# Griffin mixer with a hierarchical MoE on one core: the output projection feature-major, logits from un-normalised sums, one routing pass, early expert slots

## The chip, the core and the metric

The kernel runs on 1 core of one Trainium2 chip. The metric is the device time of one execution in microseconds (us), lower is better. The kernel before took 1117.38 us, the median of 3 runs that lay between 1115.88 and 1118.61.

## What is computed

One layer on T = 520 tokens of 1024 features in float32: a prompt of 512 tokens, and 8 sample tokens that continue from a cache of 128 keys and values and a recurrent state.

```python
u = x @ w_in + b_in        # split into lru_x, lru_y, q, k, v, gate_lru, gate_attn
rec = rg_lru(causal_conv4(lru_x)) * gelu(lru_y)
att = window_attention(q, k, v, sinks)     # window 128, 16 heads, 4 kv heads of 64
merged = sigmoid(gate_lru) * (rec @ w_lru_out) + sigmoid(gate_attn) * (att @ w_attn_out)
x1 = layer_norm(ALPHA * x + merged @ w_o, ln1_g, ln1_b)
g  = argmax(x1 @ w_group + b_group)                       # 1 of 4 groups
e1, e2 = top_2(x1 @ w_router + b_router within group g)   # of its 8 experts
ff = sum over e of weight_e * (silu(x1 @ w_gate[e]) * (x1 @ w_up[e])) @ w_down[e]
y  = layer_norm(ALPHA * x1 + ff, ln2_g, ln2_b)
```

The 32 experts have 2 + 2 + 2 MB of weights each. The last 128 keys and values, the last convolution inputs and the recurrent state are outputs too.

## The kernel before

It is written instruction by instruction, with a stream for each engine and semaphores between them.

**The mixer** runs feature-major: 60 tiles, each of 128 output features by all 520 tokens, in the order of the table TILES (L59): "lx" (the branch with convolution and scan), "k", "v", "q", "ly", then four "gl" (gates) and four "lo" (products with w_lru_out) twice, then "ga" and "ao" (with w_attn_out) likewise. A float32 product is made of three passes with rounded parts, hi by hi, hi by lo and lo by hi (passes, L758): 48 products of 260 columns in a tile. SP loads the raw weights two tiles at a time into a ring of three (half_chunk, L403), ACT makes the high part (w_hi, L1157), DVE the low one (L1447). All other steps of the mixer stand between the tiles, where the table AFTER (_place, L79) puts them, and each engine goes through the same list STEPS (L114).

**Attention** is done in 8 units (2 groups of heads by 4 blocks of 128 queries): scores on PE (L835, in two halves by "par"), exponentials on ACT, normalisation on DVE, transposes of the probabilities (probs_t, L858), product with v (attend, L878). The keys lie in kz, twice, each time with one half of its 128 rows set to zero, so that a product over 128 rows picks one kv head of two. For the sample tokens the cache is loaded by POOL's queue (L626 to L629), into cK and into cV, whose row 0 takes the new value; it is transposed (cache_t, L889) and used at the steps "ss", "st" and "sp" (sample_pv, L919). DVE's first copy of transposed probabilities waits for these loads and for the stores of the keys and values (L1587).

**Output projection, first norm, router** run token-major. w_o is split whole in advance (wo_hi L1213, wo_lo L1491). mix (L965) makes 240 products of 512 columns for the five token tiles, the 8 sample tokens first (ORDER). For each tile DVE adds the residual, takes the statistics and scales (stats1 L1749, scale1), PE transposes the normalised rows (x1_t) and makes the logits. choose (L1800) picks groups and experts, for tiles 0 to 2 (EARLY) while PE is still at work and for the last two (LATE) behind it; then follow ranks and slot tables (L1856 to L1920). SP stores the rows of x1, from which POOL gathers (fetch, L678).

**Experts**: 64 token slots for each of the 32. PE transposes the gathered block, DVE copies it (copy_xt, L1923), gate and up products (gate_up, L1052), transposes, SiLU, down product (L1093), scaled rows, which POOL scatters by adding. The weights come in 96 chunks of 2 MB through a ring of nine slots (chunk L452, next_chunks L512), which reuses the memory of the mixer; SP fills it from the merge on, slot by slot as that memory comes free. At the end x1 is read back (xr2, L534), added to the two scattered halves and normalised (stats2, scale2, finish), and POOL adds the bias of some tiles (L751).

## Time and profile before

| what | before |
|---|---|
| median of 3 runs, us | 1117.38 |
| span of the profiled execution, us | 1115.6 |
| PE busy / weight loads | 936.1 us (84%) / 631.1 us (57%) |
| DVE / ACT / POOL busy | 403.5 / 267.6 / 120.9 us |
| moved by DMA | 268.84 MB, mean 241 GB/s |
| chain that ended last | PE 50%, DMA 27%, DVE 10% |

The page has the span of its execution, 1115.6 us, from the first instruction to the last; no other time of that execution is given, and the three runs stand 0.3 to 3.0 us above it. Instructions are named by line, engine, operation and tile (out<-in). Times in the rows are us from the span's start, and the bracket at a row's end gives the idle time of the engine before it and what released it. The chain of waits is followed back from the last instruction, so it shows at each moment what work the end depended on. "PE is busy" includes matmuls that run at a lower granted clock.

### The profile page before, as it was taken

The page shows a single profiled execution, that of the slowest core. Times are in us where ns is not written, and L with a number is a line of the kernel's source. Part 1 is how long each engine was busy: PE and PEld are TensorE (multiplying, and loading weights), DVE is VectorE, ACT ScalarE, POOL GpSimd, SP SyncE. Part 2 cuts the span into 40 slices and gives each one's busy share as a digit, 9 for nine tenths or more (in the row PEclk, how much of TensorE's full clock was granted, in tenths as well). Part 3 has the DMA queues.
Part 4 walks back from the last instruction along what each step waited for, and adds up shares of the span by engine and source line. Part 5 has one row for each costly group of instructions (what it writes and reads, how often), then busy time and mean ns, then how long its engine had stood idle before and what let it go on. Part 6 is the DMA issues. An engine that isn't in the chain of part 4 may idle for free.

```text
span 1115.6 us, 14382 instructions
## 1 busy us (share of the span) xinstructions
PE 936.1 (84%) x5619; PEld 631.1 (57%) x5619; DVE 403.5 (36%) x874; ACT 267.6 (24%) x508; POOL 120.9 (11%) x195
## 2 busy tenths in 40 slices
PE   7999952999999999999927998888887887887844
PEld 6999952888999998978823333322222222222311
DVE  4765831776564545265561111010110011001126
ACT  3556430444344342311110111100110011011111
POOL 3000401000000000000012122011111111110003
PEclk8999985999999999999957999999999999989986
DMA  9233440211122142723494899999999999999962
GB/s 290 76 77 76 127 96 21 75 42 52 62 77 76 55 135 77 195 100 137 176 416 179 336 422 420 422 421 424 422 422 421 423 424 423 420 422 423 422 243 112
DMA packets 87896, 268.84 MB, mean 241 GB/s; under 512 B 32657, under 2 KB 59405, under 8 KB 67330
## 3 DMA queue, kind: packets, MB, share of 16 engines
q1 hardware_dynamic: 77602, 254.89, 58.8%
q0 software_dynamic: 10240, 13.21, 3.6%
q8 instruction: 37, 0.61, 0.2%
q14 instruction: 17, 0.14, 0.0%
HBM read 263.17 MB, written 15.16 MB: 249 GB/s over the span
## 4 chain that ended last, share of the span: by engine, by line
PE 50%; DMA 27%; DVE 10%; SPq 4%; another core or an unknown queue 3%; ACT 3%; issue 2%; POOLq 0%; POOL 0%; DVEq 0%; ACTq 0%
DMA slot<-in_w_up 26%; PE ps L764 25%; PE ps L1066 7%; PE ps L1093 5%; PE ps L981 5%; SPq L459 4%; PE ps L851 2%; PE ps L805 1%; PE ps L885 1%; DVE rawL L1450 1%; PE ps L875 1%; DVE hL L1536 1%; PE ps L1049 1%; PE ps L1001 1%
## 5 line engine op out<-in xcount | busy, mean ns | idle before, releaser
L1066 PE MATMUL ps<-slot,xt 128*64 128x512 f32 x512 | 248.3, 634 | 71.5 <-DMA slot<-in_w_up 70.5
L1067 PE MATMUL ps<-slot,xt 128*64 128x512 f32 x512 | 248.6, 635 | 0.0
L1066 PEld LDWEIGHTS ps<-slot,xt 128*64 128x64 f32 x512 | 69.3, 144 | 222.1 <-issue 152.8
L764 PE MATMUL ps<-xTh,wh 128*128 128x260 f32 x704 | 149.4, 294 | 1.5 <-DVE rawL L1450 1.5
L764 PE MATMUL ps<-xTl,wh 128*128 128x260 f32 x704 | 144.0, 287 | 0.0
L764 PE MATMUL ps<-xTh,rawL 128*128 128x260 f32 x704 | 144.0, 286 | 0.0
L1928 DVE COPY xt<-ps 128x512 f32<-128x512 f32 x32 | 22.1, 692 | 295.8 <-PE ps L1049 295.8
L1093 PE MATMUL ps<-slot,hT 128*64 128x512 f32 x512 | 116.9, 598 | 1.4 <-DVE hT L1938 1.4
L764 PEld LDWEIGHTS ps<-xTh,wh 128*128 128x128 f32 x704 | 112.4, 194 | 2.8 <-issue 1.8
L764 PEld LDWEIGHTS ps<-xTl,wh 128*128 128x128 f32 x704 | 111.5, 194 | 0.0
L764 PEld LDWEIGHTS ps<-xTh,rawL 128*128 128x128 f32 x704 | 110.9, 193 | 0.0
L1450 DVE TENSOR_TENSOR rawL<-raw,wh 128x1024 fp32r<-128x1024 f32 x60 | 73.0, 1221 | 71.2 <-ACT wh L1162 70.8
L1366 ACT ACTIVATE gu<-ps 128x512 f32<-128x512 f32 x32 | 19.1, 597 | 327.6 <-PE ps L1067 327.6
L686 POOL DMA_INDIRECT ff_half<-ys,idD x32 | 32.8, 1024 | 379.8 <-ACT ys L1374 379.8
L1162 ACT ACTIVATE wh<-raw 128x1024 fp32r<-128x1024 f32 x60 | 62.9, 1051 | 41.0 <-PE ps L764 20.1
L1067 PEld LDWEIGHTS ps<-slot,xt 128*64 128x64 f32 x512 | 69.3, 144 | 0.0
L1093 PEld LDWEIGHTS ps<-slot,hT 128*64 128x64 f32 x512 | 34.0, 136 | 60.6 <-issue 55.4
L1934 DVE TENSOR_TENSOR sgm<-sgm,ps 128x256 f32<-128x256 f32 x32 | 13.5, 421 | 134.2 <-ACT sgm L1381 134.2
L1374 ACT ACTIVATE ys<-ps,tabW 128x512 f32<-128x512 f32 x32 | 22.0, 687 | 120.2 <-PE ps L1093 120.2
L875 PE MATMUL ps<-ident,sS 128*128 128x128 f32 x112 | 15.4, 279 | 37.1 <-DVE pT L1600 34.4
L1254 ACT ACTIVATE sS<-sS,nm 128x256 f32<-128x256 f32 (+1 forms) x64 | 30.1, 471 | 53.0 <-DVE es L1575 53.0
L680 POOL DMA_INDIRECT xg<-x_half,idG x32 | 33.6, 1050 | 27.7 <-POOL idG L694 26.9
(314 smaller groups left out, 1210.2 us busy)
## 6 DMA issues: line engine op xcount, KB each, us to landing
slot<-in_w_down SPq DMA_DIRECT2D x32, 2048.0 KB, 28.7
slot<-in_w_gate SPq DMA_DIRECT2D x64, 1024.0 KB, 27.8
slot<-in_w_up SPq DMA_DIRECT2D x64, 1024.0 KB, 32.4
raw<-in_w_in SPq DMA_DIRECT2D x18, 1024.0 KB, 5.1
raw<-in_w_in SPq DMA_DIRECT2D x16, 256.0 KB, 4.5
raw<-in_w_lru_out SPq DMA_DIRECT2D x4, 1024.0 KB, 5.1
raw<-in_w_attn_out SPq DMA_DIRECT2D x16, 256.0 KB, 4.6
wo_raw<-in_w_o SPq DMA_DIRECT2D x4, 1024.0 KB, 8.6
```

The source lines that it names most:

```text
L459: sp.dma_start(dst[:, 4 * n:4 * n + 4, :].rearrange("p j f -> p (j f)"), src).then_inc(signal, 16)
L680: pool.indirect_dma_start(out=dst[:, :], out_offset=None, in_=x1_half, in_offset=bass.IndirectOffsetOnAxis(ap=index[:, 0:1], axis=0), boun ...
L686: pool.indirect_dma_start(out=ff_half, out_offset=bass.IndirectOffsetOnAxis(ap=index[:, 0:1], axis=0), in_=src[:, :], in_offset=None, boun ...
L764: last = mm(out_of[:, a, 0:HT], w[:, k, :], x[:, k, a * HT:(a + 1) * HT], start=(k == 0 and n == 0), stop=(k == KT - 1 and n == 2))
L875: last = nc.tensor.transpose(bank[to][:, h * P:(h + 1) * P], sS[par][:, h, kt * P:(kt + 1) * P], ident[:, :])
L981: last = mm(out[0:ROWS[n], h, :], x[:, k, cols], w[:, h * 512:(h + 1) * 512], start=(k == 0 and p == 0), stop=(k == KT - 1 and p == 2))
L1066: mm(out[0:CAP, :], tokens, w[:, q, :], start=start, stop=stop)
L1067: last = mm(out[CAP:P, :], tokens, w[:, 4 + q, :], start=start, stop=stop)
L1093: last = mm(out[a * CAP:(a + 1) * CAP, :], h[:, q, :], w_down[:, 2 * q + a, :], start=(q == 0), stop=(q == 3))
L1162: sc.activation(whi(t), wcol(t, raw), ACT.Copy).then_inc(s_hi, 1)
L1254: sc.activation(sS[par][:, h, lo:256], sS[par][:, h, lo:256], ACT.Exp, bias=nm[:, par, h:h + 1], accum_out=dn[:, par, h:h + 1]).then_inc(s ...
L1450: v.tensor_tensor(wcol(t, rawL), wcol(t, raw), whi(t).bitcast(F32), ALU.subtract).then_inc(s_lo, 1)
```

## The change

- **Output projection.** Eight more tiles, "wo", run feature-major behind the last "ao" tile, with their weights on the path of the others. The merged input is written to mgH and mgL. The residual x = xTh + xTl is made by POOL in zT, and DVE evicts a "wo" tile as zT = 2 ALPHA zT + product (the merged input is doubled, hence 4 EPS).
- **Logits from sums.** The router's weights times the norm's gain (wrG), and their column sums (s1c), are made between the tiles (router_weights). PE multiplies zT by wrG behind each "wo" tile, and DVE applies each row's mean and root afterwards.
- **Norm.** PE transposes zT, ACT copies it to zn, DVE takes the statistics of five full row tiles, ACT takes one root and scales the rows. Gain and bias aren't applied there: copy_xt does it on the gathered block (g8, b8), and DVE on x1 at the end, before the second norm. POOL's queue stores x1.
- **Routing.** choose runs once, for all tiles.
- **Scores.** The keys lie once in kT. Four products of 64 rows a call alternate between the halves of the array and between two banks. A call covers other heads than before (hh in place of par).
- **Cache.** cV is loaded with all 128 rows and its row 0 overwritten after that. The wait for it, and for the stores of keys and values, stands at the first "lo" tile.
- **Expert slots.** With the memory laid out anew, SP loads six of the nine slots while the projection runs, in another order.

Cut to its core:

```diff
+         + [("wo", i) for i in range(8)])
...
-for _k in range(KT):
-    _place(FIRST["ga"] + 11 + _k // 2, ("wo", _k))
-EARLY, LATE = slice(0, 3), slice(3, TT)
+_place(FIRST["ga"] + 9, ("lw", 0))
+_place(FIRST["ga"] + 11, ("lw", 1))
+_place(FIRST["ga"] + 13, ("lw", 2))
+for _k in range(KT - 1):
+    _place(FIRST["wo"] + 1 + _k, ("lg", _k))
+ALL = slice(0, TT)
...
# SP, in the loop over half_chunk(hc), and behind it
                 if hc == 24:
-                    sp.wait_ge(s_proj, FIRST["lo"] + 12)
+                    chunk(2, 1, 1)
+                    sp.wait_ge(s_rec, 8)
...
+                if hc == 32:
+                    sp.wait_ge(s_zx, 8)
+                    chunk(0, 0, 0)
+                    chunk(1, 0, 0)
+                    sp.wait_ge(s_mg, 8)
+                    chunk(2, 0, 0)
+            chunk(0, 1, 1)
+            chunk(1, 1, 1)
...
+            sp.wait_ge(s_proj, NT)
             chunk(0, 2, 2)
             chunk(1, 2, 2)
+            sp.wait_ge(s_zt, TT)
+            sp.wait_ge(s_lg, 1)
             chunk(2, 2, 2)
...
-            for dst, src in ((ln2G, A["ln2_g"]), (ln2B, A["ln2_b"])):
+            for dst, src in ((lnG, A["ln1_g"]), (lnB, A["ln1_b"]), (ln2G, A["ln2_g"]), (ln2B, A["ln2_b"])):
...
# POOL
-            pool.dma_start(cV[1:P, :, :], A["cache_v"][:, 1:WIN, :, :].rearrange("b w k d -> w b (k d)")).then_inc(s_cv_ld, 16)
-            pool.dma_start(cV[0:1, :, :], snew[:, 256:512]).then_inc(s_cv_ld, 16)
+            pool.dma_start(cV[:, :, :], A["cache_v"].rearrange("b w k d -> w b (k d)")).then_inc(s_cv_ld, 16)
...
+            pool.wait_ge(s_cv_ld, 16)
+            pool.dma_start(cV[0:1, :, :], snew[:, 256:512]).then_inc(s_cv_ld, 16)
             pool.wait_ge(s_oc_out, 16 * 9)
             gp.memset(qz[:, :, :], 0.0).then_inc(s_qz, 1)
...
+            pool.wait_ge(s_pv, NUNIT)
+            for i in range(8):
+                if i == 3:
+                    pool.wait_ge(s_mg, 8)
+                gp.tensor_tensor(zT[:, i, :], xTh[:, i, :].bitcast(F32), xTl[:, i, :].bitcast(F32), ALU.add).then_inc(s_zx, 1)
...
# PE, scores
-                for h in range(GRP):
-                    last = mm(pair[2][:, h // 2, (h % 2) * 256 + lo:(h % 2) * 256 + 256], qT[:, 4 * p2 + h, n * P:(n + 1) * P],
-                              kz[:, p2, par, (n - 1) * P + lo:(n + 1) * P], start=True, stop=True)
+                for h2 in range(2):
+                    for par in range(2):
+                        half = slice(par * HD, (par + 1) * HD)
+                        last = mm(pair[2][:, par, h2 * 256 + lo:h2 * 256 + 256], qT[half, 4 * p2 + 2 * hh + h2, n * P:(n + 1) * P],
+                                  kT[half, p2, (n - 1) * P + lo:(n + 1) * P], start=True, stop=True)
...
+            def logits(k):
+                for m in range(TT):
+                    last = mm(bank[6][:, m * NL:(m + 1) * NL], zT[:, k, cols(m)], wrG[:, k, :],
+                              start=(k == 0 and m == 0), stop=(k == KT - 1 and m == TT - 1), skip_group_check=True)
...
# DVE, probs_t
-                if u == 0:
-                    dve.wait_ge(s_kv_out, 64)
-                    dve.wait_ge(s_cv_ld, 32)
...
# DVE, first "lo" tile, and the "wo" tiles
+                        dve.wait_ge(s_kv_out, 64)
+                        dve.wait_ge(s_cv_ld, 32)
...
+                elif kind == "wo":
+                    v.scalar_tensor_tensor(out=halves(zT[:, i, :]), in0=halves(zT[:, i, :]), scalar=2.0 * ALPHA,
+                                           in1=pair[t % 2][:, :, 0:HT], op0=ALU.mult, op1=ALU.add).then_inc(s_evd, 1)
...
# DVE, copy_xt
-                v.tensor_copy(xt[j][:, :], bank[0]).then_inc(s_xte, 1)
+                v.tensor_tensor(by_slot(xt[j][:, :]), by_slot(bank[0]), per_slot(g8), ALU.mult).then_inc(s_xte, 1)
+                dve.wait_ge(s_xte, 2 * e + 1)
+                v.tensor_tensor(by_slot(xt[j][:, :]), by_slot(xt[j][:, :]), per_slot(b8), ALU.add).then_inc(s_xte, 1)
...
# DVE, before the second norm
+            for m, n in enumerate(ORDER):
+                r = ROWS[n]
+                link(v.tensor_tensor(xr2[n][0:r, :], xr2[n][0:r, :], lnG[0:r, :], ALU.mult))
+                v.tensor_tensor(xr2[n][0:r, :], xr2[n][0:r, :], lnB[0:r, :], ALU.add).then_inc(s_xw, 1)
```

How the order on the engines changes, at three places. First DVE at the first attention unit (sS are the probabilities, pT their transposes, rawL the low part of a weight tile). Before:

```order
L1585 TENSOR_SCALAR sS_101<-sS_101,dn 128x128 x3
L1600 COPY pT<-ps 128x256 [waits cache_v_loaded,kv_stored,probs_T]
L1450 TENSOR_TENSOR rawL_87<-raw_84,wh_90 128x8x128 [waits w_hi]
L1600 COPY pT<-ps 128x256 [waits cache_v_loaded,kv_stored,probs_T]
L1450 TENSOR_TENSOR rawL_87<-raw_84,wh_91 128x8x128 [waits w_hi]
L1668 TENSOR_SCALAR y_122<-y_122 128x520 [waits tile_read_by_act]
```

And now:

```order
L1542 TENSOR_SCALAR sS_102<-sS_102,dn 128x128 x3
L1555 COPY pT<-ps 128x256 [waits probs_T]
L1411 TENSOR_TENSOR rawL_88<-raw_85,wh_91 128x8x128 [waits w_hi]
L1555 COPY pT<-ps 128x256 [waits probs_T]
L1411 TENSOR_TENSOR rawL_88<-raw_85,wh_92 128x8x128 [waits w_hi]
L1621 TENSOR_SCALAR y_123<-y_123 128x520 [waits tile_read_by_act]
```

The order is the same, and the two waits for the cache and the stores are gone from the copies.

Second, PE at the end of the output projection. Before, the products of the fifth token tile (woH, woL by mgH, mgL) have logits (wr) and transposes (ident) of other tiles between them:

```order
L981 MATMUL ps<-woL_127,mgH 128x512 x2
L981 MATMUL ps<-woH,mgL 128x512 x2
L1001 MATMUL ps<-wr,x1T_136 8x36 [waits x1_T_copied]
L1001 MATMUL ps<-wr,x1T_136 8x36 x7
L992 MATMUL ps<-ident,x_135 128x128 [waits x1_T_copied,x1_ready]
L992 MATMUL ps<-ident,x_135 128x128 x7
L981 MATMUL ps<-woH,mgH 128x512 [waits ln_stats]
L981 MATMUL ps<-woH,mgH 128x512
L981 MATMUL ps<-woL_126,mgH 128x512 x2
L981 MATMUL ps<-woH,mgL 128x512 x2
```

Now the last "wo" tile is followed by the logits of sums and by all transposes:

```order
L766 MATMUL ps<-mgL,wh_92 128x260 x2
L766 MATMUL ps<-mgH,rawL_86 128x260 x2
L951 MATMUL ps<-wrG,zT 128x36 [waits tile_read_by_dve]
L951 MATMUL ps<-wrG,zT 128x36 x4
L990 MATMUL ps<-ident,zT 128x128 x7
L990 MATMUL ps<-ident,zT 128x128 [waits tile_read_by_dve]
L990 MATMUL ps<-ident,zT 128x128 x6
L990 MATMUL ps<-ident,zT 128x128 [waits tile_read_by_dve]
...
L951 MATMUL ps<-wrG,zT 128x36 [waits tile_read_by_dve]
...
L990 MATMUL ps<-ident,zT 128x128 [waits z_copied]
```

Nothing normalised is waited for here any more, and the logits' last set stands behind three tiles of transposes.

Third, DVE between the last projection product and the choice (st and mv are the statistics, lgG and lgE the logits of groups and experts). Before, the last token tile:

```order
L1757 SCALAR_TENSOR_TENSOR z_132<-xre_130,ps 128x1024 [waits token_tile_loaded3,sum_ready,dve_order]
L1744 BN_STATS st_140<-z_132 128x6 [waits dve_order]
L1746 BN_STATS st_140<-z_132 128x6
L1747 BN_AGGR mv<-st_140 128x2 [waits dve_order]
L1766 SCALAR_TENSOR_TENSOR z_132<-z_132,mv,lnG 128x1024 [waits ln_stats,ln1_loaded]
L1769 RECIPROCAL mv<-mv 128x1 [waits ln_root,dve_order]
L1773 SCALAR_TENSOR_TENSOR x_134<-z_132,mv,lnB 128x1024 [waits x1_T,x1_stored0,dve_order]
L1780 TENSOR_TENSOR lgG<-ps,rb 128x4 [waits router_constants,logits]
L1781 TENSOR_TENSOR lgE<-ps,rb 128x32
L1780 TENSOR_TENSOR lgG<-ps,rb 128x4 [waits router_constants,logits]
L1781 TENSOR_TENSOR lgE<-ps,rb 128x32
L1804 TENSOR_REDUCE w_154<-lgG 128x2 [waits logits_kept]
```

Now:

```order
L1652 SCALAR_TENSOR_TENSOR zT<-zT,ps 128x520 [waits residual_placed,tile_projected] x4
L1720 BN_STATS st_137<-zn_124 128x6 [waits z_copied]
L1722 BN_STATS st_137<-zn_124 128x6
L1723 BN_AGGR mv<-st_137 128x2 [waits dve_order]
...
L1723 BN_AGGR mv<-st_137 128x2 [waits dve_order]
L1773 RECIPROCAL mv<-mv 128x5 [waits ln_root]
L1774 SCALAR_TENSOR_TENSOR nb<-mv 128x5 [waits dve_order]
L1783 TENSOR_TENSOR lt<-s1c,nb 128x180 [waits logits,ln_factors]
L1784 TENSOR_TENSOR lg<-ps,mv 128x180 [waits dve_order]
L1786 TENSOR_TENSOR lt<-lt,s1c 128x180 [waits dve_order]
L1787 TENSOR_TENSOR lgG<-lg,lt 128x20 [waits dve_order]
L1788 TENSOR_TENSOR lgE<-lg,lt 128x160 [waits dve_order]
L1745 TENSOR_REDUCE w_154<-lgG 128x5 [waits router_constants,dve_order]
```

The residual, the gain and the bias are gone from here; the statistics of all five tiles stand together, and five instructions turn the sums into logits. Behind them the choice has rows of 160 elements where it had 96 and 64.

## Rows read from the trace of the kernel before

**Rows 1.** The page's 40 slices of the span: PE, and what DMA moved.

```profile
PE   7999952999999999999927998888887887887844
...
GB/s 290 76 77 76 127 96 21 75 42 52 62 77 76 55 135 77 195 100 137 176 416 179 336 422 420 422 421 424 422 422 421 423 424 423 420 422 423 422 243 112
```

**Rows 2.** Timeline of DVE, 185 to 190 (start, us, ..., idle before, releaser).

```profile
189.03 0.42 DVE L1600 COPY pT<-ps 128x256 f32<-128x256 f32 x1 [36.29 <-DMA cV<-snew]
```

**Rows 3.** Timeline of PE, 188 to 192, and chain of waits, 180 to 210.

```profile
189.60 1.09 PE L875 MATMUL ps<-ident,sS 128*128 128x128 f32 x4 [34.37 <-DVE pT L1600]
...
190.69 7.13 PE ps L764 x48
...
199.80 5.74 PE ps L764 x48
```

**Rows 4.** DMA issues: KB of each, us from issue to landing.

```profile
cK<-in_cache_k POOLq DMA_DIRECT2D x1, 1024.0 KB, 8.8
...
cV<-in_cache_v POOLq DMA_DIRECT2D x1, 1016.0 KB, 23.7
...
cV<-snew POOLq DMA_DIRECT2D x1, 8.0 KB, 53.6
```

**Rows 5.** Chain of waits, 260 to 420, line L851: first and last of twelve.

```profile
268.93 1.73 PE ps L851 x8
...
397.41 1.93 PE ps L851 x8
```

**Rows 6.** Timeline of PE, 1050 to 1075: one expert's down product.

```profile
1064.33 3.60 PE L1093 MATMUL ps<-slot,hT 128*64 128x512 f32 x16
```

**Rows 7.** Chain of waits, 488 to 600.

```profile
491.07 22.25 PE ps L981 x96
...
538.06 1.71 PE ps L1001 x16
...
595.54 1.12 PE ps L1066
```

**Rows 8.** Timeline of ACT, 500 to 570.

```profile
505.04 1.28 ACT L1335 ACT_TABLE_LOAD   x1 [26.45 <-DVE mv L1747]
...
563.35 1.02 ACT L1342 ACTIVATE x1T<-ps 128x1024 f32<-128x1024 f32 x1 [4.65 <-PE ps L992]
```

**Rows 9.** Timeline of DVE, 555 to 580.

```profile
556.85 0.69 DVE L1744 BATCH_NORM_STATS2 st<-z 128x6 f32<-128x512 f32 x1
...
558.17 0.21 DVE L1747 BATCH_NORM_AGGREGATE mv<-st 128x2 f32<-128x12 f32 x1
...
568.38 0.16 DVE L1804 TENSOR_REDUCE w<-lgG 128x2 f32<-128x8 f32 x1
...
570.93 0.22 DVE L1790 TENSOR_REDUCE w<-esel 128x2 f32<-128x64 f32 x1
...
574.70 0.17 DVE L1849 TENSOR_REDUCE w<-g 128x5 f32<-128x20 f32 x1
```

**Rows 10.** Windows: busy us of five engines; then clock, DMA share, GB/s.

```profile
610.00:620.00 10.00, 10.00 (x50) 3.70 (x48) 1.53 (x3) 1.65 (x3) 0.77 (x1) 1.00 0.49 172
620.00:630.00 10.00, 10.00 (x50) 3.69 (x46) 0.69 (x1) 1.01 (x2) 1.72 (x4) 1.00 0.99 414
```

**Rows 11.** Groups of instructions: busy us, mean ns of one, idle before.

```profile
L1928 DVE COPY xt<-ps 128x512 f32<-128x512 f32 x32 | 22.1, 692 | 295.8 <-PE ps L1049 295.8
...
L751 POOL TENSOR_TENSOR yout<-z,ln2B 8x1024 f32<-8x1024 f32 x1 | 2.3, 2343 | 14.7 <-DVE z L1996 14.7
```

**Rows 12.** Timeline of DVE, 1078 to 1095.

```profile
1080.20 1.21 DVE L1978 TENSOR_TENSOR f<-f,f 8x1024 f32<-8x1024 f32 x1 [10.26 <-DMA f<-ff_half]
...
1092.74 1.22 DVE L1980 SCALAR_TENSOR_TENSOR z<-xr,ps 128x1024 f32<-128x1024 f32 x1 [2.00 <-PE ps L1144]
```

**Rows 13.** Timelines of POOL, 190 to 200, and DVE, 215 to 222.

```profile
194.25 0.54 POOL L637 MEMSET qz<- 128x512 f32 x1 [1.42 <-DMA out_conv_sample<-oc]
...
219.55 0.88 DVE L1626 COPY qz<-qT 64x32 f32<-64x32 f32 x4
```

538 lines of the change are left out of this document (234 added, 304 removed).

## The prediction

> **What bounds the kernel now.** I read the page's time slices first. PE is busy almost everywhere up to slice 22, and from slice 23 on the DMA engines move some 422 GB/s, until the last two slices [rows 1]. So there are three stages: projections and attention, bound by PE; a stretch around the first norm and the routing, where a chain of small steps sets the time; and the expert stage, which waits for 201 MB of expert weights. I then read the waits, which show one hole in the first stage: DVE sits 36.29 us before it copies the first transposed probabilities at 189.03, released by the DMA cV<-snew [rows 2]. PE is idle 34.37 us before 189.60 for it, and then runs its next tile at a lower clock, 7.13 us where such a tile otherwise takes 5.74 [rows 3]. The DMA answers say why that transfer is late: the load of cV from 127 partitions and the one-row store behind it on POOL's queue land 23.7 and 53.6 us after their issue, while cK, the same form with 128 partitions, takes 8.8 us [rows 4]. Last I read the chain of waits, for the attention scores, the output projection and the routing.
>
> **The change, part by part** (the sum is made against the span of 1115.6; the median of the runs is 1.8 above it).
>
> *The wait for the cache.* DVE's copy of unit 0 no longer waits for kv_stored and cache_v_loaded; the wait stands at the first "lo" tile, 13 tiles later. cV is loaded with all 128 partitions, and the new row is written behind it. PE gets back 34.4 us of idle time, and 1.4 us of the tile at the lower clock (7.13 - 5.74). What is late next? PE's transposes of the second half need DVE's 0.42 us copy, and the tile behind them has its weights already: it follows without a gap [rows 3]. I find nothing that is late by more than 1 us. **-35.8.** Bounds: -25, if the queue stays slow and the sample part then waits (below), and -37.
>
> *The scores.* Each call had four products of 128 contraction rows, half of them zeros; now there are four of 64 rows, in pairs on the two halves of the array that write different banks. Between 260 and 420, where PE never idles, twelve such calls lie on the chain, ten with 256 columns at 1.73 to 1.93 us and two with 128 at half of that, 20.3 us in all; rows 5 are the first and the last [rows 5]. The trace has no product with 64 contraction rows. From below: it costs what it cost (0). From above: two run at once, half the time (-10.1). The nearest row is the expert's down product, where pairs share the array by output columns: 16 products of 512 columns in 3.60 us, 0.225 us each [rows 6], against 0.216 for 256 columns in rows 5. So there, too, pairs run at twice the rate, and I take **-10.1**. The Trainium skill ("TensorEngine Tiling (Array Packing)", Key Properties) says that a change of the tiling mode drains TensorE, which speaks against 16 such short calls between full tiles; no row prices the drain, and by the rule at its worst the sum would be that of the first rival.
> The other changes here (k written by one ACT instruction and not two, no zeroing of kz, two copies less into kS) lie beside PE's work: 0.
>
> *Output projection.* Before, from the end of the last "ao" tile (491.07) to the first gate product (595.54) there are 104.5 us. They start with 240 products of 512 columns, 0.232 us each (96 in 22.25) [rows 7]. Now there are 8 tiles of 5.75 us, 46.0, and between them six sets of logits, each 10 records at 0.107 (16 in 1.71 [rows 7]), 6.4: the last tile ends at 52.4. Behind it come a seventh set (1.1) and 16 transposes (some 1.8) until the first row tile of sums is whole: 55.3. ACT copies it in 1.02 [rows 8], then DVE takes statistics of five tiles at 1.55 each (556.85 to 558.38 [rows 9]), 7.75; ACT's copies and PE's other transposes hide beside them: 64.1. The root now has to load ACT's table behind the last statistics, 1.28 [rows 8], and itself takes 0.3; reciprocal and factor 0.4: 66.2. The logits from sums are five DVE instructions of up to 180 elements, 1.6: 67.8. Then the choice for all five tiles. For two tiles it took from 568.38 to 574.70, 6.3, of which 0.35 is one odd instruction; one takes 0.16 at 8 elements and 0.22 at 64 [rows 9], so each of the 16 wide ones, now at 160, gains 0.1, together 1.6: 7.6. The four instructions on token numbers, beside PE's work before, are now on the path, 0.8: 76.2. From there to the first gate product all is as before: 595.54 - 574.70 = 20.8; and the block's copy gets a second DVE instruction, 0.7 like its first [rows 11]. In all 97.7 for 104.5: **-6.8**. Bounds: -11 (the choice grows less, the table load hides) and -1 (PE at half clock in the transposes, ACT's scaling of the rows in front of the routing's exponentials).
> Beside this: POOL's eight sums x = hi + lo, each about half of a 2.34 us addition [rows 11]. Three are made before; the other five start when the merge is done and take 6 us, while tile 3 of the new ones is read 23 us later. SP's loads of expert 0 wait for them, and the weights of the last two tiles queue behind 6 MB of them, 15 us at 420 GB/s; they are needed some 20 us after. Both are covered. The stores of x1 move to POOL's queue and to the end; the clearing of xg waits for them, but ends some 10 us ahead of the tables.
>
> *Expert slots.* Six of nine slots are filled while the projection runs; I cost this at nothing. In the trace before, the first experts find their weights too: the DMA share falls to 0.49 at 610 to 620, because the next load waits for the first expert's down product, and is 0.99 from 620 on [rows 10]. That point moves with the first gate product, 24 us behind it, in both kernels. What follows is bytes: 6.3 MB of weights and 0.5 of rows an expert at 422 GB/s, 16 us, against 56 records of PE at 50 in 10 us [rows 10], 11.2. So the doubled copy (1.4 us, behind which lie 3.6 of PE's down product) is covered by 4 us or more in each expert. Its cover gone, it would cost up to 0.7 each.
>
> *The end.* Gain and bias of the first norm are now put on x1 before it is added: ten DVE instructions of 1.22 (as [rows 12]), 12.5 us, after the rows are loaded, behind four broadcast loads and not two (1 MB more, 2.5 us). DVE was idle for 10.26 us before 1080.20 [rows 12]. The rows seem to be there at 1073 now, so 1075; DVE is done at 1087.5, 7 late; two tiles later it had 2.00 us of idle time [rows 12], so **+4.5** to the end. Bounds: +0.3 (the work starts at 1070) and +7.
>
> Sum: -35.8 - 10.1 - 6.8 + 4.5 = -48.2. 1115.6 - 48.2 = 1067.4 by the span, **1069 by the median**.
>
> **The rivals.**
> 1. *The halves don't overlap.* Then rows 5 stay as they are: 1079. For it: no row with 64 contraction rows, and the drain of the page named above. Against: rows 6.
> 2. *The hole comes back in part.* The sample part needs cK, cV and the cleared qz, which POOL reaches only behind its stores. It cleared qz at 194.25, and DVE filled it at 219.55 [rows 13]; with everything 36 us earlier DVE wants it at 183.5. If the queue stays as slow as before, DVE stalls there for 11: 1080. Against: cK's 8.8 us for 128 partitions. The Trainium skill ("DMA: Bandwidth & Descriptors", the section on why a DMA increments its semaphore by 16) says that 127 partitions can put a transfer on one engine, with exceptions on this queue; by it the new load would be as quick as cK's. That agrees with rows 4.
> 3. *The early slots pay.* If the ring were not full when the first expert starts, six or seven chunks of 5 us would leave the critical stage, up to 30 us: 1039. Against: rows 10.
> 4. *Slower than before.* The two DVE products of a block, read through a fourfold pattern with a repeated factor, could hold PE's next gate product. PE gives them 4.3 us (down product and transposes), and the bytes another 4. Only over 8.3 us for the pair would the experts slow down, and at 9.8 (1.5 x 32) all 48 us would be gone; at 11 us the time is 1155. The present copy takes 0.69 [rows 11], so it would need instructions seven times as long.
>
> **How the numbers follow.** Forecast 0.62; rival 1 alone 0.16; rival 2 alone 0.11; both 0.04 (1090); rival 3 0.04; rival 4 0.03. About 0.2% (2 us) is what a measurement here can tell from none. All but rival 4 are far faster: 0.96 faster, 0.01 same, 0.03 slower. The bounds of the middle terms add up to some 9 us either way around 1069, and with rivals 1 and 2 taken in, the range is 1058 to 1085.
>
> **What would show it.** No DVE wait on cV above a few us, PE busy through 155 to 190, and the first "ly" tile at 5.74. Score calls of 0.9 us with 256 columns. 97 to 98 us from the last "ao" tile to the first gate product, 52 of them to the last "wo" tile, with a table load between statistics and root. DMA idle before the first expert, then 422 GB/s from 24 us behind it. Ten DVE instructions on x1 that end some 7 us after the last scattered rows could be read. Wrong would be: another wait of tens of us in the sample part, PE waiting for DVE's block copy, or the first expert less than 90 or more than 105 us behind the last "ao" tile.

## The result, and the profile after

The changed kernel takes 1088.14 us (median of 4 runs, 1086.75 to 1089.44), beside it the kernel before 1117.62: a ratio of 0.9741 with a 95% interval of 0.9727 to 0.9754. It is faster, as forecast, but by 29.5 us and not by 48, and lies 3 us above the range. Its profiled execution has a span of 1085.0 and took 1086.75, 1.8 us more, and it is the fastest of the four. The kernel before has the same 1.8 us in every later run, so its span of 1115.6 belongs to an execution near its median. By the two spans the difference is -30.6, where the sum of the prediction said -48.2.

The span falls into five stages. The marks are starts or ends of PE's products in the two profiled executions (their times before and after in brackets):

| stage | before | after | difference | forecast |
|---|---|---|---|---|
| start to the first score call (134.56; 137.24) | 134.56 | 137.24 | +2.7 | 0 |
| to the sample tokens' scores (220.69; 186.11) | 86.13 | 48.87 | -37.3 | -35.8 |
| to the end of the last "ao" tile (491.07; 451.59) | 270.38 | 265.48 | -4.9 | -10.1 |
| to the first gate product (595.54; 555.15) | 104.47 | 103.56 | -0.9 | -6.8 |
| to the end (1115.6; 1085.0) | 520.06 | 529.85 | +9.8 | +4.5 |

Only the second stage came out as forecast. The page's slices of the changed kernel answer to [rows 1]; each column stands for 27.1 us:

```profile
PE   5999999899999999989079987887778788888742
...
GB/s 294 83 45 82 195 84 80 39 47 71 79 79 61 141 80 117 79 367 124 246 131 312 417 422 424 419 421 423 424 420 422 423 423 422 421 424 423 399 189 79
```

The hole in slices 6 and 7 is gone. In slice 18 (461 to 488) DMA moves 367 GB/s, and PE has an 8 among nines: there stands the output projection. In slice 20 PE's digit is 0, which is the stretch of statistics and routing.

The DMA answers, in the place of [rows 4]:

```profile
cK<-in_cache_k POOLq DMA_DIRECT2D x1, 1024.0 KB, 8.7
cV<-in_cache_v POOLq DMA_DIRECT2D x1, 1024.0 KB, 10.7
...
cV<-snew POOLq DMA_DIRECT2D x1, 8.0 KB, 4.0
```

cV now lands as quickly as cK. The chain of waits between 230 and 262, in the place of [rows 5]:

```profile
235.12 1.06 PE ps L856 x8
236.18 5.94 PE ps L766 x48
...
251.88 5.77 PE ps L766 x48
```

A score call with 256 columns takes 1.06 us, a little more than half of 1.73 to 1.93. The tile behind it takes 5.94, where a tile behind something else takes 5.77.

The stage that failed most plainly is the output projection. The chain of waits from the last "ao" tile on:

```profile
454.33 8.28 POOL zT L642 x5
...
465.09 19.15 DMA raw<-in_w_o
...
484.26 1.06 ACT wh L1147
...
486.50 0.70 DVE zT L1652
...
488.54 7.37 PE ps L766 x48
...
510.68 1.68 PE ps L990 x15
...
555.15 1.12 PE ps L1051
```

and the timelines of PE and DVE at the same place:

```profile
487.24 1.30 PE L951 MATMUL ps<-wrG,zT 128*128 128x36 f32 x10 [3.53 <-DVE zT L1652]
```

```profile
485.35 1.22 DVE L1411 TENSOR_TENSOR rawL<-raw,wh 128x1024 fp32r<-128x1024 f32 x1 [14.64 <-ACT wh L1147]
```

POOL's five sums take 8.28 us (1.66 each, where I put 1.2), SP then issues the first chunks of expert 0, and only behind them the weights of "wo" tiles 6 and 7, which land 19.15 us later. ACT waits for them, DVE's low part waits for ACT, and DVE's eviction of tile 3 stands behind it in DVE's order; PE's logits wait for that eviction. So PE is idle for 3.53 us and does the next tile at the lower clock in 7.37. From the last product (509.6) on, the rest is as forecast: 45.5 us to the first gate product, where the steps of the prediction gave 45.3 (97.7 less 52.4).

At the end, DVE's timeline, in the place of [rows 12]:

```profile
1037.63 1.21 DVE L1917 TENSOR_TENSOR xr<-xr,lnG 8x1024 f32<-8x1024 f32 x1 [6.91 <-DMA xr<-x_half]
...
1048.44 1.22 DVE L1918 TENSOR_TENSOR xr<-xr,lnB 128x1024 f32<-128x1024 f32 x1
1049.65 1.21 DVE L1945 TENSOR_TENSOR f<-f,f 8x1024 f32<-8x1024 f32 x1
```

The rows of x1 land at 1037.6, the ten instructions follow, and the first sum of scattered rows starts at 1049.65: 494.5 us behind the first gate product, where it was 484.7 before.

### The profile page after: what moved, and what is told of

Its sections match the earlier page's. It is cut to its first block, busy times and chain, and to the rows that moved or that the text cites. A ratio compares the mean times of both kernels' runs of the same rounds, so it can differ in the third digit from the quotient of the medians.

```text
span 1085.0 us, 14679 instructions
## 1 busy us (share of the span) xinstructions
PE 913.7 (84%) x5765; PEld 623.9 (58%) x5765; DVE 424.3 (39%) x879; ACT 268.5 (25%) x503; POOL 128.5 (12%) x205
## 4 chain that ended last, share of the span: by engine, by line
PE 50%; DMA 29%; DVE 10%; SPq 6%; ACT 2%; issue 2%; POOL 1%; DVEq 0%; POOLq 0%; ACTq 0%
PE ps L766 29%; DMA slot<-in_w_up 24%; PE ps L1051 8%; PE ps L1078 4%; SPq L477 4%; DMA xr<-x_half 2%; DMA raw<-in_w_o 2%; PE ps L808 1%; PE ps L890 1%; PE ps L856 1%; PE ps L880 1%; PE ps L1034 1%; DMA vec<-in_ln_b 1%; DVE hL L1492 1%; POOL zT L642 1%
## 5 line engine op out<-in xcount | busy, mean ns | idle before, releaser
L1051 PE MATMUL ps<-slot,xt 128*64 128x512 f32 x512 | 242.2, 620 | 79.3 <-DMA slot<-in_w_up 77.0
L1052 PE MATMUL ps<-slot,xt 128*64 128x512 f32 x512 | 242.5, 621 | 0.0
L1051 PEld LDWEIGHTS ps<-slot,xt 128*64 128x64 f32 x512 | 67.9, 142 | 225.8 <-issue 147.7
L1884 DVE TENSOR_TENSOR xt<-ps,g 128x512 f32<-128x512 f32 x32 | 22.1, 692 | 297.1 <-PE ps L1034 297.1
L1411 DVE TENSOR_TENSOR rawL<-raw,wh 128x1024 fp32r<-128x1024 f32 x68 | 84.1, 1241 | 86.9 <-ACT wh L1147 86.5
L1147 ACT ACTIVATE wh<-raw 128x1024 fp32r<-128x1024 f32 x68 | 71.3, 1052 | 79.5 <-PE ps L766 43.4
L1052 PEld LDWEIGHTS ps<-slot,xt 128*64 128x64 f32 x512 | 67.9, 141 | 0.0
L642 POOL TENSOR_TENSOR zT<-xTh,xTl 128x520 f32<-128x520 f32 x8 | 13.1, 1661 | 276.6 <-PE ps L890 207.7
```

Source lines behind the costliest of these rows:

```text
L642: gp.tensor_tensor(zT[:, i, :], xTh[:, i, :].bitcast(F32), xTl[:, i, :].bitcast(F32), ALU.add).then_inc(s_zx, 1)
L1051: mm(out[0:CAP, :], tokens, w[:, q, :], start=start, stop=stop)
L1052: last = mm(out[CAP:P, :], tokens, w[:, 4 + q, :], start=start, stop=stop)
L1147: sc.activation(whi(t), wcol(t, raw), ACT.Copy).then_inc(s_hi, 1)
L1411: v.tensor_tensor(wcol(t, rawL), wcol(t, raw), whi(t).bitcast(F32), ALU.subtract).then_inc(s_lo, 1)
L1884: v.tensor_tensor(by_slot(xt[j][:, :]), by_slot(bank[0]), per_slot(g8), ALU.mult).then_inc(s_xte, 1)
```

## The experiments

Thirteen kernels ran. Each is given with its edit, what was expected and what came out; times are medians of 4 runs, and the ratio to the kernel before is taken from runs on the same chip. A difference in us, where nothing else is said, is to the changed kernel's 1088.1. It compares different chips, on which the kernel before had medians of 1116.1 to 1118.1, so it holds to some 2 us only: the run with w_o ahead, for one, is 5.6 us below the changed kernel by the medians and 7.0 by the ratios.

### One part alone in the kernel before: cV with 128 rows

```diff
-pool.dma_start(cV[1:P, :, :], cache_v[:, 1:WIN] ...); pool.dma_start(cV[0:1, :, :], snew[:, 256:512])
+pool.dma_start(cV[:, :, :], cache_v ...)
 ...                                     # the outputs of the convolution
+pool.wait_ge(s_cv_ld, 16); pool.dma_start(cV[0:1, :, :], snew[:, 256:512])
```

> The kernel before with one part of the change alone: cV is loaded with all 128 partitions, and its row 0 overwritten behind the outputs of the convolution. The wait at unit 0 stays where it was. Theory: the form with 127 partitions was the whole of the hole, and that the wait was moved brought nothing by itself, since the loads land some 15 us before DVE comes to it. So the time falls by 36 to 37 us, 1117.5 to about 1081, below the whole change's 1088. Rival: the wait's place matters too, because the stores or the row land late; then DVE still waits several us at unit 0 and the gain is under 32.

1080.94 us, ratio 0.9675 (0.9659 to 0.9691): -35.7 from the kernel before on that chip, and 7 us **below** the whole change. cV lands 10.7 us after its issue, and DVE's copy at unit 0 has no idle time before it:

```profile
152.03 0.42 DVE L1601 COPY pT<-ps 128x256 f32<-128x256 f32 x1
```

The theory holds. This one edit gives more than the whole change, so everything else in it costs 7 us in sum. (That the wait alone be moved wasn't tried: in the kernel before, snew lies under pT, and the wait protects it.)

### 127 rows in the changed kernel

```diff
-pool.dma_start(cV[:, :, :], cache_v ...)
+pool.dma_start(cV[1:P, :, :], cache_v[:, 1:WIN] ...)
```

> The changed kernel with cV loaded from 127 partitions as before, and the new row stored behind it; the wait stays at the first lo tile. Theory: it was the form with 127 partitions that made the transfer take over 50 us (128 partitions: 10.7 us from issue to landing), and POOL's queue stood still behind it, so the clearing of qz comes at about 195 as before and DVE, which reaches it at 184, waits 11 us there with PE behind it: +11 us, 1099 (my rival 2). Rival: it was the order on the queue (the row store ahead of the outputs of the convolution) and not the form; then cV lands in about 11 us and the time stays at 1088.

1104.26 us, ratio 0.9887 (0.9871 to 0.9904): +16.1, more than expected. The load takes 63.6 us, and POOL's queue stands still behind it:

```profile
cV<-in_cache_v POOLq DMA_DIRECT2D x1, 1016.0 KB, 63.6
```

```profile
195.65 3.06 POOL L626 DMA_DIRECT2D out_conv_sample<-oc  x6 [55.56 <-issue]
```

```profile
202.82 0.95 DVE L1579 COPY qz<-qT 64x32 f32<-64x32 f32 x4 [9.38 <-POOL qz L632]
```

DVE waits 9.4 us for the cleared qz, which comes at 202 and not at 195: POOL gets on at 195.65 (189.24 in the kernel before), and the stores of the convolution's outputs, for which the clearing waits, go out only then. The sample tokens' scores are 17.9 us later than in the changed kernel, of which 8.5 are PE's wait for qz. That is rival 2 of the prediction. It had no term for another part of the delay: while the load runs, the loads of raw weights on SP's queue, 1 MB each, land 20.7 us after their issue (median of the three issued from 145 on), 5.0 in the changed kernel, and ACT, behind it DVE and PE, wait for them. ACT's timeline:

```profile
165.85 1.06 ACT L1147 ACTIVATE wh<-raw 128x1024 fp32r<-128x1024 f32 x1 [11.05 <-DMA raw<-in_w_in]
```

PE then sits idle for 3.62 and 2.46 us behind such waits and runs the next tiles at a lower clock (7.2 and 6.9 us from the first start to the last end, where 6.0 is usual). With the run before it the form of the transfer is shown to be the cause, not the order on the queue.

### The scores over 128 rows

```diff
-mm(..., qT[half, ...], kT[half, ...])
+mm(..., qT[:, ...], kT[:, ...])
```

> The changed kernel with the score products over all 128 rows of the key tile and not over 64 (each then sums two heads, so the probabilities are others; count, columns and banks stay). Theory: the pairs do run at the same time, and the whole call falls from 1.73 to 1.93 us to 1.06, but each 64-row call costs the tile behind it 0.2 us (5.95 where 5.74 is usual). Then here the call is back at 1.7 to 1.9, the tile behind at 5.74, and the time is 0.44 to 0.64 us times 12 to 16 calls longer: +6 to +9 us, 1094 to 1097. Rival: the 0.2 us has another source than the 64-row form; then the tile behind a call stays at 5.95 and the time is 10 us longer, 1098.

1094.43 us, ratio 0.9785 (0.9769 to 0.9802): +6.3 (4.9 by the ratios). Each product here sums two heads, so its probabilities aren't the layer's; count and columns of the products are the same. The chain has the old call back, and the tile behind it is short again:

```profile
261.92 1.73 PE ps L856 x8
263.64 5.75 PE ps L766 x48
```

So the 64-row form is worth 5 to 6 us, and the 0.2 us on the next tile comes with it: of 0.67 to 0.87 that a call saves, a quarter to a third is given back. The stage from the sample tokens' scores to the last "ao" tile is 5.1 us longer than in the changed kernel (270.6 for 265.5). The Trainium skill ("TensorEngine Tiling (Array Packing)", Key Properties) says that a change of the tiling mode drains TensorE; the 0.2 us agrees with that. A call's second pair of records starts 0.32 us behind its first, the others 0.21 apart (next run), which may be part of it. No row shows the drain by itself.

### The scores, not alternating between the halves

```diff
-for h2 in range(2):
-    for par in range(2):
+for par in range(2):
+    for h2 in range(2):
```

> The changed kernel with the four products of a score call in another order: both of one half of the array, then both of the other, and not in turn. Same products, rows, columns and banks. Theory: the call is short because two neighbouring products on different halves run at the same time, and the 0.2 us on the tile behind is the price of going back to all rows; then here only the middle pair can overlap, a call of 256 columns takes about 1.4 us where it takes 1.06 (and 1.8 with 128 rows), and the time is 4 to 5 us longer, 1092. Rival: the halves work through their products each by itself, or a product over 64 rows costs half whatever is beside it; then the call stays at 1.06 and the time at 1088.

1087.28 us, ratio 0.9745 (0.9729 to 0.9761): no difference from the changed kernel's 0.9741. The chain:

```profile
243.16 1.07 PE ps L856 x8
244.23 5.95 PE ps L766 x48
```

The theory fell: that neighbouring products lie on different halves isn't what makes the call short. The starts of the records settle what does. Here are the first two records of a call in the changed kernel, in this run, and in the run with 128 rows (the length is from the start of the first to the end of the second; one alone has 0.48, 0.48 and 0.38):

```profile
235.05 0.49 PE L856 MATMUL ps<-kT,qT 64*128 64x256 f32 x2
```

```profile
234.22 0.49 PE L856 MATMUL ps<-kT,qT 64*128 64x256 f32 x2
```

```profile
237.27 0.60 PE L856 MATMUL ps<-kT,qT 128*128 128x256 f32 x2
```

With 64 rows two records start within about 0.01 us of each other, in either order, and from the second pair on a pair follows every 0.21 us; with 128 rows one record follows every 0.22 us. So the records run two at a time, each at the pace of a full one, and a 64-row product doesn't cost half by itself. Which half of the array a record is on the trace doesn't say.

### The end without gain and bias on x1

```diff
-for m, n in enumerate(ORDER):            # 10 DVE instructions
-    xr2[n] = xr2[n] * lnG; xr2[n] = xr2[n] + lnB
```

> The changed kernel without the ten DVE instructions that put gain and bias of the first norm on x1 at the end (x1 enters the second norm without them; everything else stays). Theory: these ten are the whole of what the stage behind the first gate product lost, because x1's rows land at 1037.6 and the scattered sums about 2 us later, so all 12 us but 2 lie on the path. Then the time falls by 9.8 us, 1088.1 to about 1078, and from the first gate product to the end it is 520 us as before. Rival: the end is late because the rows of x1 land late or PE's sums do, and the ten only fill that time; then the gain is under 3 us. Second rival: the doubled copy of the expert blocks costs in the expert stage; then the stretch stays above 525 us.

1081.74 us, ratio 0.9665 (0.9644 to 0.9686): -6.4 (8.5 by the ratios), between theory and rival. From the first gate product to the end it took 522.8 us, 7.1 less than the changed kernel and 2.7 more than the kernel before. PE's sums now wait for the scattered rows, as they did in the kernel before (chain of waits):

```profile
1043.47 6.93 DMA f<-ff_half
...
1050.45 5.96 PE ps L1129 x8
```

The ten instructions account for 7.1 of the 9.8 us. The other 2.7 can't be laid to the change's end: the kernel before with only cV mended, whose experts and end are the old ones, takes 522.3 us there, 2.2 more than the kernel before. Why isn't shown.

### PE does all the sums at the end

```diff
-f0[n] += f1[n]  (DVE, tiles 0 and 1);  xr2[n] = xr2[n] * lnG + lnB  (DVE)
+PE: ps = f0 + f1 + ALPHA * lnB, for all five tiles;  xr2[n] = xr2[n] * lnG  (DVE)
```

> The changed kernel with the same arithmetic done elsewhere at the end: the bias of the first norm, scaled once, is added by PE as a third product with the identity in each sum of scattered rows, PE makes the sums of all five tiles (two more banks), and DVE does one multiplication by the gain per tile. DVE has 7 instructions of 1.2 us less between the landing of x1's rows and the last tile, six of them ahead of or between the first tiles. Theory (DVE's work on x1 is what the end waits for): first sum of the second norm at about 1044.5 and not 1050.9, and the time 6 to 8 us lower, 1080 to 1082. Rival (PE's sums or the arrival of the scattered rows bound the end, as the run without these instructions had it, 6.4 us faster and not 9.8): the gain is less than that run's, under 5 us, because PE now has 50% more to do for each tile at the lower clock.

1091.97 us, ratio 0.9775 (0.9757 to 0.9793): **+3.8**. The rival named the right bound, but it expected a gain under 5 us, and this is a loss. The chain of waits of the end, and PE's timeline:

```profile
1041.95 33.14 PE ps L1128 x60
```

```profile
1041.95 3.58 PE L1128 MATMUL ps<-f,ident 8*8 8x512 f32 x4 [6.54 <-DMA f<-ff_half]
1045.33 1.91 PE L1128 MATMUL ps<-lnB,ident 8*8 8x512 f32 x2
1047.03 3.62 PE L1128 MATMUL ps<-f,ident 8*8 8x512 f32 x4
```

PE is the bound for 33 us. Each tile has half as many products again, and the first ones run at a granted clock of 0.50: the tile of 8 rows takes 10.3 us there (1041.95 to 1052.28), where a tile of 128 rows later takes 5.2 at the full clock. At the same lower clock four records of 8 rows take 3.58 us and four of 128 rows 3.78, so the small tile isn't cheaper.

### w_o ahead of the first chunks

```diff
-    if hc == 32:  wait s_zx 8; chunk(0,0,0); chunk(1,0,0); wait s_mg 8; chunk(2,0,0)
+# the same five lines, behind the loop over half_chunk
```

> The changed kernel with the first three early chunks of expert 0 issued behind the last half chunk of w_o, not ahead of it; the waits are the same. Theory: the last two tiles of w_o landed at 484.2 because they stood on SP's queue behind the wait for POOL's sums and behind 6 MB of expert weights; ACT's and DVE's in-order streams then held the eviction that PE's logits wait for. With the order turned PE has no idle time there (3.53 us now) and no tile at the lower clock (7.37 where 5.8 is usual), so the time falls by 5 to 5.5 us, to about 1083. Rival: the experts profit from chunks that are there earlier, and the gain is given back behind the first gate product: 0 to -2 us.

1082.53 us, ratio 0.9678 (0.9662 to 0.9694): -5.6, as the theory said. PE has no idle time there, and from the last "ao" tile to the last product it takes 52.7 us where the prediction said 52.4. From the last product to the first gate product it is 45.4, as before the edit (45.5), so nothing is given back.

### No early slots at all

```diff
 if hc == 24:
-    chunk(2, 1, 1)
-if hc == 32:  ... chunk(0, 0, 0); chunk(1, 0, 0); ... chunk(2, 0, 0)
-chunk(0, 1, 1); chunk(1, 1, 1)
 ...
 sp.wait_ge(s_zt, TT); sp.wait_ge(s_lg, 1)
+for e in range(2):  for c in range(3):  chunk(c, e, e)
```

> The changed kernel with no expert weights ahead of the routing's last logits: the six early chunks are issued with the others once all of zT is transposed, at about 511. Theory: what is loaded early brings nothing, as PE's first gate product comes 44 us behind that point, in which 420 GB/s fill all nine slots (18 MB), and w_o's last tiles are no longer held up: the time is lower by what the turned order gave, 5 us, 1083, with at most 2 us lost again where the last slots are not full. Rival: the early slots pay; then the experts wait at their start and the time is 1092 or more.

1086.99 us, ratio 0.9735 (0.9718 to 0.9751). The 5.4 us of the projection are won (52.7 from the last "ao" tile to the last product), but behind it 6.4 are lost: 51.9 from there to the first gate product, not 45.5. So it is 4.5 us slower than the kernel with w_o ahead (6.4 by the ratios). The reason isn't one that I had named. Chain of waits, 500 to 600:

```profile
522.70 18.39 DMA x_half<-zn
...
545.89 6.87 DMA xg<-x_half,idG
```

and the windows of both kernels (busy us of PE, PEld, DVE, ACT, POOL; granted clock, DMA share, GB/s), first this run, then the changed kernel:

```profile
530.00:540.00 10.00, 4.25 (x19) 4.25 (x20) 9.14 (x29) 0.00 (x0) 0.00 (x0) 0.52 1.02 425
540.00:550.00 10.00, 0.36 (x3) 0.14 (x2) 0.56 (x3) 0.00 (x0) 5.91 (x11) 0.65 1.01 429
```

```profile
530.00:540.00 10.00, 0.69 (x20) 0.61 (x20) 8.94 (x35) 0.21 (x1) 3.15 (x6) 0.50 0.21 82
540.00:550.00 10.00, 4.44 (x20) 4.22 (x20) 7.37 (x23) 0.00 (x0) 0.65 (x2) 0.66 0.00 0
```

The stores of x1 and the first gather run beside 425 GB/s of expert weights: the last rows are stored 18.4 us after their scaling (4.0 in the changed kernel), so that POOL, which clears xg behind them, issues the first gather 2.4 us later, counted from the last product; and that gather takes 6.87 us where it takes 2.87 in the changed kernel. Together that is the 6.4. So early slots don't pay by feeding the experts sooner; they pay by leaving the DMA engines free while the routing's own small transfers run.

### The vector loads on ACT's queue

```diff
-sp.dma_start(vec[R_G1:R_B1, :], ...); sp.dma_start(vec[R_B1:NVEC, :], ...)
+act.dma_start(vec[R_G1:R_B1, :], ...); act.dma_start(vec[R_B1:NVEC, :], ...)
```

> The changed kernel with the two small loads of the first norm's gain and bias into the vector tile (8 rows of 512 B each) issued on ACT's queue at the start, not as the last two of thirteen on SP's. Theory: PE's first tile waits for this tile's transpose, which came 4.7 us later than before by these two loads, and the stages in front of the attention start 2.6 us late for it; the time falls by about 2.6 us, to 1085.5. Rival: the late landing has to do with the other loads at the start (weights, x), whoever issues the two; then within 0.5 us of 1088.

1088.04 us, ratio 0.9730 (0.9714 to 0.9746): nothing, the theory fell. PE's first tile began at 20.3 as before. This led to the next kernel.

### POOL's two cache copies late

```diff
-pool.dma_start(k_win_sample, cache_k ...); pool.dma_start(v_win_sample, cache_v ...)   # at the start
 gp.memset(qz[:, :, :], 0.0)
+pool.dma_start(k_win_sample, cache_k ...); pool.dma_start(v_win_sample, cache_v ...)
```

> The changed kernel with POOL's two copies of the old cache rows into the outputs (1 MB each, DRAM to DRAM) issued after the clearing of qz and not at the start. Theory, formed after the move of the two vector loads to ACT's queue brought nothing: the start is late because POOL no longer clears kz (two times 0.96 us), issues these two copies at 7.5 and not at 9.5, and they collide with the small loads that PE's first tile waits for. With the copies out of the start, PE's first tile begins at 16.9 or earlier where it began at 20.3 to 22.7, and the time falls by 3.5 us or more, to 1084.5 or less. Rival: the loads of weights and x make the small ones late, whatever POOL does; then PE's first tile stays at 20 or later and the time within 1 us of 1088.

1082.38 us, ratio 0.9688 (0.9672 to 0.9704): -5.8, more than expected. The vector tile is transposed at 14.62 and the first tile begins at 16.2. POOL's timeline in the kernel before, then in the changed one:

```profile
9.51 0.62 POOL L612 DMA_DIRECT2D out_k_win_sample<-in_cache_k  x1
```

```profile
7.52 0.62 POOL L606 DMA_DIRECT2D out_k_win_sample<-in_cache_k  x1
```

PE's transpose of the vector tile in the kernel before, in the changed one and in this run:

```profile
14.25 0.31 PE L930 MATMUL ps<-ident,vec 108*128 108x108 f32 x1
```

```profile
18.98 0.47 PE L935 MATMUL ps<-ident,vec 124*128 124x124 f32 x1 [5.80 <-DMA vec<-in_ln_b]
```

```profile
14.62 0.47 PE L935 MATMUL ps<-ident,vec 124*128 124x124 f32 x1 [1.71 <-DMA vec<-in_ln_b]
```

The last load of the vector tile, as SP issues it in the changed kernel:

```profile
8.73 0.31 SPq L458 DMA_DIRECT2D vec<-in_ln_b  x1
```

POOL lost two instructions on kz of 0.96 us each, so it issues its two copies of 1 MB 2 us earlier, the first at 7.52. The last four of the thirteen small loads of the vector tile (7.72 to 8.73) are now behind it, where the last of eleven (8.07) was ahead of it at 9.51; and PE's transpose of that tile, behind which its first tile stands, comes 4.7 us later. That the copies at the start make it late is shown by this run. That the 2 us are the whole difference from the kernel before is argued: the copies weren't tried at 9.5 with the rest as it is. In the ten profiles of changed kernels with the copies at the start the first tile begins at 20.3 to 22.7, in the three with late copies at 16.1 to 17.1; the first score call follows at 137.1 to 140.3 and at 133.3 to 133.9, 4.7 us apart in the mean.

### One DVE instruction less in a block's copy

```diff
-v.tensor_tensor(xt[j], xt[j], per_slot(b8), ALU.add)
```

> The changed kernel without the second DVE instruction of a block's copy (the bias of the first norm is left out of the experts' input). Theory: it is covered by the bytes in every expert but stands once on the path, in front of the first gate product: 0.7 us, so 1087.4, within what can be told from 1088.1. Rival: it lies on the path in each of the 32 experts, 0.7 us each at most: up to 22 us less, 1066.

1085.77 us, ratio 0.9718 (0.9702 to 0.9735), against 0.9741 (0.9727 to 0.9754): 2 us less or nothing, and far from the rival's 22. From the first gate product to the last down product it is 479.0 us, and 479.3 in the changed kernel, so in the experts it costs nothing.

### Two combinations

The first takes the order of w_o, the late copies, and PE's sums.

> The changed kernel with three of these edits together: the chunks of expert 0 behind the last half chunk of w_o, POOL's two copies late, and the end with PE's sums. If the three are independent, their gains add up: 5.6 us (measured) + 3.5 + 6 to 8, so 1071 to 1073. Rival: what is won at the start or in the projection is lost behind, since the stage of the expert weights starts with a ring that is as full as before and then runs by bytes; then only some 7 us remain, 1081.

1081.68 us, ratio 0.9684 (0.9668 to 0.9700). The three add up as they were measured alone: -5.6 - 5.8 + 3.8 = -7.6 from 1088.1 gives 1080.5. The theory's 1071 to 1073 missed because the third was taken for a gain; the rival's 1081 was met by luck, since nothing of what was won at the start and in the projection is lost behind (479.4 us from the first gate product to the last down product, 479.3 in the changed kernel). The second has another end:

```diff
+lnB = ALPHA * lnB                                   # DVE, while it waits for x1's rows
-xr2 = xr2 * lnG + lnB for all tiles, then z = ALPHA * xr2 + sum
+tiles 0, 1: xr2 = ALPHA * (xr2 * lnG) + lnB, z = xr2 + (f0 + f1), sums on DVE
+tiles 2 to 4: xr2 = xr2 * lnG between the other tiles, z = ALPHA * xr2 + ps, PE: ps = f0 + f1 + lnB
```

> The changed kernel with expert 0's first chunks behind the last half chunk of w_o, POOL's two copies late, and another end than the one that was slower: PE adds the scaled bias only in its sums of the last three tiles, DVE keeps the sums of the first two, and its multiplications by the gain stand between the tiles and not all ahead of them. Theory: start and projection give 5.6 + 5.7 us as measured, 1076.8, and DVE has three instructions less and starts the second norm 7 us earlier, of which some 4 reach the end: 1073. Rival: PE's sums with their third product, at the lower clock, bound the end again; then 1077 or more.

1071.69 us, ratio 0.9594 (0.9578 to 0.9610), 16.4 below the changed kernel and 9.3 below the one with only cV mended (the theory said 1073). DVE starts the second norm's first sum at 1034.68, 6.1 behind the landing of x1's rows (13.3 in the changed kernel), and PE's sums are just in time:

```profile
1034.68 1.21 DVE L1960 TENSOR_TENSOR z<-xr,f 8x1024 f32<-8x1024 f32 x1
...
1045.49 1.22 DVE L1957 SCALAR_TENSOR_TENSOR z<-xr,ps 128x1024 f32<-128x1024 f32 x1 [0.25 <-PE ps L1127]
```

## Why the prediction was wrong

By the spans the sum was 17.6 us too low. The stages give it as +2.7 at the start, -1.5 at the wait for the cache, +5.2 at the scores, +5.9 at the output projection and +5.3 at the end.

**The wait for the cache: right.** -37.3 for -35.8, with the cause that [rows 4] suggested. The rival with 127 rows in the changed kernel came at 16 us where I had 11: the wait for qz was as I described it, and the late weights beside the slow load, 20.7 us for 5.0, were in no step.

**The scores: right in kind, a term mis-sized.** I took half the time of [rows 5] from the nearest row [rows 6], -10.1. The twelve calls on the chain now take 11.9 us (ten at 1.06, two at 0.65) where they took 20.3, -8.4. The prediction named the drain as a threat that no row prices, and put it at 0. A call lasts 1.06 us and not the 0.9 of half the time, and 0.2 us are lost on each tile behind a call, 2.4 in twelve. What is left, 6.0, agrees with the run with 128 rows. The stage won less, 4.9: the sample tokens' part, up to the first of the twelve calls, takes 49.0 us where it took 48.2, though its two calls are shorter too, and there the 32 records of sample_pv behind a call take 4.7 us for 3.6 (3.6 also in the run with 128 rows). The mechanism, two products at once, is borne out by the starts of the records; it doesn't need neighbours on different halves, as the run with the other order shows.

**The output projection: the step "Both are covered" failed.** The sums of the steps up to the last product (52.4) and behind it (45.3) were right within 0.3 us, as the run with w_o ahead shows (52.7 and 45.4). The sentence on SP's queue had the right transfer and too small a delay: 15 us for 6 MB, where POOL's sums took 8.3 (I put 6), SP's issues 2.5 and the transfer 19.2, 30 in all from the end of the merge; and I asked when tiles 6 and 7 need their weights, not what stands behind them in ACT's and DVE's order. There it is the eviction of tile 3, and through the logits PE itself. Price: 5.6 us.

**The start: a term that was set to 0.** "No zeroing of kz ... lie beside PE's work: 0" holds for POOL's time and not for what POOL does next. Issued 2 us earlier, the two copies of 1 MB stand ahead of the last loads that PE's first tile needs. The start is 2.7 us later in the profiled execution. Without the copies there the kernel is 5.8 us faster by the medians and 4.7 by the profiles, and the first score call comes even earlier than in the kernel before (133.3 to 133.9 for 134.56).

**The end: mis-sized.** I had DVE 7 us late and took 2.0 off for its idle time and half a us more, +4.5; it was +9.8. The rows of x1 landed 482.5 us behind the first gate product, 3 later than I took; 12 us of DVE follow, and the first sum is 9.8 late. Of that 1.2 us lie ahead of the last down product (479.3 us from the first gate product for 478.1), and the old kernel with only cV mended has 479.1 there. Of the idle time of 2.00 us 1.5 were won back: from the first sum to the addition of the fifth tile DVE takes 20.1 us where it took 21.7. The rest is a wait of 0.48 for PE's last sum, which now waits for DVE and runs by itself, at a granted clock of 0.50 in its first 4 us. Another 1.5 us are lost behind DVE's last instruction: from its end to the end of the span it is 6.8 us, where it was 5.4. No step had that, and it isn't the change's own for the most part, as the kernel before with only cV mended has 6.4 there.

```profile
1063.02 6.62 PE L1129 MATMUL ps<-f,ident 128*128 128x512 f32 x8 [6.19 <-DVE mv L1723]
```

**The early slots: right at 0, for the wrong reason.** Against loading them only behind the projection they are worth 6.4 us, which no step had, and the order in which they were put costs 5.6.

The rival "slower than before" (DVE's doubled copy) stayed away: the cover of 4 us held. With start, queue and end mended, the last combination runs at 1071.7. That it is near the 1069 of the sum is in part luck: it has another end, and its start is earlier than the one the sum took.

## What to carry to other kernels

When a wait of tens of us stands in a profile, mend its transfer alone and measure that first: here a load of 127 partitions made into one of 128 was worth more than the whole change with all its other parts. When work is taken off an engine, ask what that engine issues next and what this will collide with; when a large transfer is put ahead of a small one on a queue, follow the small one through every in-order stream that waits for it. A transfer in idle DMA time is worth its room even if nobody waits for its data: it leaves the engines free for the small transfers of the next critical stretch.

## What was new about the chip

- A load to 127 partitions of 8 KB each on POOL's queue took 53 to 64 us to its landing or that of the row behind it, and to 128 partitions 10.7 us. The Trainium skill ("DMA: Bandwidth & Descriptors", on why a DMA increments its semaphore by 16) puts 127 partitions on one engine, with an exception for some direct copies on this queue. This trace agrees with the rule and not with the exception: from 165 to 188 in the kernel before, when little else moves, the mean busy share of the 16 DMA engines is 0.06, one in sixteen, at 24 GB/s.
- While it ran, loads of 1 MB on SP's queue landed 20.7 us after their issue (5.0 without it), though the mean busy share of the DMA engines was 0.50 (145 to 166).
- While the load from 127 partitions ran in the changed kernel, POOL stood for 55.56 us between two issues of small stores behind it: not only the data was late, the issuing engine was held.
- Products of 8 rows with an 8 by 8 identity and 512 columns cost PE nearly as much as those of 128 rows: 3.58 us for four records, and 3.78 for four of a full tile behind them, both at a granted clock of 0.50.
- Four products of 64 rows, two on each half of the array, ran two records at a time: starts 0.01 us apart, and from the second pair on a pair every 0.21 us, whether the halves alternate in the program or not.
- Four stores of 0.5 MB each landed 14.5 us after their issue in the median beside a stream of weights (416 GB/s in all), and 3.6 in the changed kernel, where most of them ran after it.
